# A hybrid decoder layer on eight cores: softmax sums in groups of 12, 12 and 16 tiles, matmuls during the first loads, gate values in five parts, another order ahead of head 0

### Which function is being tuned?

```python
x, mem: (2, 4096, 2048), (2, 256, 2048)
q_a, k_a, v_a, z_a, u_g, v_g, z_g, q_c, z_c, g_logit = split(x @ w_in)
y_a = moba_attention(q_a, k_a, v_a) * silu(z_a)   # 8 heads of 128, blocks of 256 keys:
                                                  # the 3 best past blocks and the own one, causal
u, v = gelu(u_g), layer_norm(gelu(v_g))
y_g = u * (tril(w_s) @ v + b_s) * silu(z_g)       # 8 groups, chunks of 128 positions
y_c = memory_attention(q_c, mem @ w_mem_k, mem @ w_mem_v) * silu(z_c)
merged = sum(sigmoid(g_logit[i]) * (y_i @ w_branch_i))
out = layer_norm(alpha * x + merged @ w_out)
```

### What does the change do?

Four things. The sums are made after tiles 11, 23 and 39 of a head in place of each fourth, and `pT` has 16 buffers in place of 8. TensorE runs 48 matmuls of ones by ones, 128 columns each, before it waits for the first load. The gate values are made in five parts, of pairs 0, 1-2, 3-4, 5-6 and 7, and the loads are ordered for that. Ahead of head 0 the projections `zg` and `u` and the mixing come before `z`.

```diff
+GROUP_ENDS = (11, 23, 39)
+def group_of(ui):
+    return sum(ui > end for end in GROUP_ENDS)
+WARM = 48
...
-        pT = [P(32 + i, 512) for i in range(8)]
+        pT = [P(kb, 512) for kb in (*range(28, 40), *range(18, 22))]
+        NP = len(pT)
...
-        W += [("z", 0, wA[24]), ("zg", 0, wA[48]), ("u", 0, wA[32])]
+        W += [("zg", 0, wA[48]), ("u", 0, wA[32]), ("z", 0, wA[24])]
...
+        VG_PARTS = [(0,), (1, 2), (3, 4), (5, 6), (7,)]
...
-            for i in range(1, 8):
-                h.dma_start(out=xT[:, 2 * i:2 * i + 2, :], in_=xo[i])...
-                load_vg(0, i + 1, 2 * i, 2 * i + 2)
-                load_vg(1, i, 2 * i, 2 * i + 2)
+            for pairs in VG_PARTS[1:]:
+                for i in pairs:
+                    h.dma_start(out=xT[:, 2 * i:2 * i + 2, :], in_=xo[i])...
+                    load_vg(0, i + 1, 2 * i, 2 * i + 2)
+                for i in pairs:
+                    load_vg(1, i, 2 * i, 2 * i + 2)
...
+            e.wait_ge(dve_c, "ones")
+            for i in range(WARM):
+                h.matmul(PS[7][:, 0:128], lhsT=onesb[:], rhs=onesb[:], start=True, stop=True)
...
-            for four in range(4):
-                for i in (2 * four, 2 * four + 1):
+            for part, pairs in enumerate(VG_PARTS):
+                k0, k1 = 2 * pairs[0], 2 * pairs[-1] + 1
+                for i in pairs:
...
-            proj(ALL8, "z", 0, 0)
-            proj(ALL8, "z", 0, 1)
             proj(ALL8, "zg", 0, 0)
             proj(ALL8, "zg", 0, 1)
             proj(ALL8, "u", 0, 0)
+            mix(ALL8, 0)
             proj(ALL8, "u", 0, 1)
-            mix(ALL8, 0)
+            proj(ALL8, "z", 0, 0)
+            proj(ALL8, "z", 0, 1)
...
-                if ui % 4 == 3:
-                    sums(hd, ui // 4)
+                if ui in GROUP_ENDS:
+                    sums(hd, GROUP_ENDS.index(ui))
...
+            def sums(hd, group):
+                u0, u1 = GROUP_ENDS[group - 1] + 1 if group else 0, GROUP_ENDS[group]
...
+                for four in range(u0, u1 + 1, 4):
+                    for n in range(4):
+                        for j in range(4):
...
+                            i = h.matmul(PS[2][32 * j:32 * j + 32, x0 - base:x1 - base], lhsT=onesb[:, 0:32], rhs=p[:, c:c + x1 - x0],
+                                         start=four == FIRST[half] and n == 0, stop=four + 3 == LAST[half] and (g is None or n == len(parts) - 1))
+                i.then_inc(pe_att.handle, pe_att.up("pv", hd, group))
...
-                    if k >= 8:
-                        e.wait_ge(pe_att, "pv", (k - 8) // NU, (k - 8) % NU // 4)
+                    if k >= NP:
+                        e.wait_ge(pe_att, "pv", (k - NP) // NU, group_of((k - NP) % NU))
...
-            for half in range(2):
-                e.wait_ge(st_v[0][half], 6)
-            gated("z", 0, sz[0], AF.Silu)
             e.wait_ge(st_k[0], 6)
             e.wait_ge(st_k[1], 7)
             gated("zg", 0, szg, AF.Silu)
             gated("u", 0, gu, AF.Gelu_apprx_tanh)
+            for half in range(2):
+                e.wait_ge(st_v[0][half], 6)
+            gated("z", 0, sz[0], AF.Silu)
```

More of the change, by code:

```diff
@@ L299, in pool_program @@
             load_vg(1, 0, 0, 2)
-            for i in range(1, 8):
-                h.dma_start(out=xT[:, 2 * i:2 * i + 2, :], in_=xo[i]).then_inc(l_xo[i + 1].handle, l_xo[i + 1].up(by=16))
-                load_vg(0, i + 1, 2 * i, 2 * i + 2)
-                load_vg(1, i, 2 * i, 2 * i + 2)
+            for pairs in VG_PARTS[1:]:
+                for i in pairs:
+                    h.dma_start(out=xT[:, 2 * i:2 * i + 2, :], in_=xo[i]).then_inc(l_xo[i + 1].handle, l_xo[i + 1].up(by=16))
+                    load_vg(0, i + 1, 2 * i, 2 * i + 2)
+                for i in pairs:
+                    load_vg(1, i, 2 * i, 2 * i + 2)
             e.wait_ge(l_vg[1][6])
@@ L309, in pool_program @@
             for half in range(2):
-                e.wait_ge(pe_proj, "vg", 3, 7, half)
+                e.wait_ge(pe_proj, "vg", 4, 7, half)
                 for j in range(2):
@@ L334, in pool_program @@
                     stream(("mk", g - 1), ("mv", g - 1))
-            stream(("q", 0), ("mk", 7), ("mv", 7), ("z", 0), ("zg", 0), ("u", 0))
+            stream(("q", 0), ("mk", 7), ("mv", 7), ("zg", 0), ("u", 0), ("z", 0))
             for hd in range(1, 8):
@@ L360, in pool_program @@
                     e.wait_ge(dve_fin, 7, 1, "y")
-                    e.wait_ge(pe_att, "pv", 7, NU // 4 - 1)
+                    e.wait_ge(pe_att, "pv", 7, group_of(NU - 1))
                     load_wbr(0)
@@ L463, in sp_program @@
                     if hd >= 1:
-                        e.wait_ge(pe_att, "pv", hd - 1, NU // 4 - 1)
+                        e.wait_ge(pe_att, "pv", hd - 1, group_of(NU - 1))
                     load_kt(nxt)
@@ L506, in pe_program, with vg_bank @@
             e = Engine(h)
-            def vg_bank(four, tt, half):
-                who = (act_vg, tt, half) if four == 0 else (dve_vg, four, tt, half)
-                return banks.take(e, ALL8, ("vg", four, tt, half), who)
-            for four in range(4):
-                for i in (2 * four, 2 * four + 1):
+            e.wait_ge(dve_c, "ones")
+            for i in range(WARM):
+                h.matmul(PS[7][:, 0:128], lhsT=onesb[:], rhs=onesb[:], start=True, stop=True)
+            def vg_bank(part, tt, half):
+                who = (act_vg, tt, half) if part == 0 else (dve_vg, part, tt, half)
+                return banks.take(e, ALL8, ("vg", part, tt, half), who)
+            for part, pairs in enumerate(VG_PARTS):
+                k0, k1 = 2 * pairs[0], 2 * pairs[-1] + 1
+                for i in pairs:
                     for ks in ([(0,), (1,)] if i == 0 else [(2 * i, 2 * i + 1)]):
@@ L520, in pe_program @@
                         for tt in range(8):
-                            if ks[0] == 4 * four:
-                                vg_bank(four, tt, 0)
+                            if ks[0] == k0:
+                                vg_bank(part, tt, 0)
                             for kc in ks:
[L524 to L527, removed]
+                                m = h.matmul(PS[tt][:, :], lhsT=xT[:, kc, tt * 128:(tt + 1) * 128], rhs=wB[:, 0, kc, :], start=kc == k0, stop=kc == k1)
+                            if ks[-1] == k1:
+                                m.then_inc(pe_proj.handle, pe_proj.up("vg", part, tt, 0))
+                for i in pairs:
                     e.wait_ge(l_vg[1][i])
                 for tt in range(8):
[L530 to L533, removed]
+                    vg_bank(part, tt, 1)
+                    for kc in range(k0, k1 + 1):
+                        m = h.matmul(PS[tt][:, :], lhsT=xT[:, kc, tt * 128:(tt + 1) * 128], rhs=wB[:, 1, kc, :], start=kc == k0, stop=kc == k1)
+                    m.then_inc(pe_proj.handle, pe_proj.up("vg", part, tt, 1))
             for hd in range(8):
@@ L656, in pv @@
                 first, last = ui == FIRST[half], ui == LAST[half]
-                p, base = pT[(hd * NU + ui) % 8], 512 * half
+                p, base = pT[(hd * NU + ui) % NP], 512 * half
                 c = 0
@@ L662, in pv @@
                     c += x1 - x0
-                if ui % 4 == 3:
-                    sums(hd, ui // 4)
[L666 to L670, removed]
-                    banks.take(e, (2,), ("d", hd, half), (dve_fin, hd, half, "d"))
[L672 to L684, removed]
@@ new lines, in pv @@
+                if ui in GROUP_ENDS:
+                    sums(hd, GROUP_ENDS.index(ui))
+            def sums(hd, group):
+                u0, u1 = GROUP_ENDS[group - 1] + 1 if group else 0, GROUP_ENDS[group]
+                half = UNITS[u0][0]
+                base = 512 * half
+                if u0 == FIRST[half]:
+                    banks.take(e, (2,), ("d", hd, half), (dve_fin, hd, half, "d"))
+                for four in range(u0, u1 + 1, 4):
+                    for n in range(4):
+                        for j in range(4):
+                            _, g, parts = UNITS[four + j]
+                            if g is None and n == 0:
+                                x0, x1, c = base, base + 512, 0
+                            elif g is not None and n < len(parts):
+                                x0, x1, c = parts[n][1], parts[n][2], sum(b - a for _, a, b in parts[:n])
+                            else:
+                                continue
+                            p = pT[(hd * NU + four + j) % NP]
+                            i = h.matmul(PS[2][32 * j:32 * j + 32, x0 - base:x1 - base], lhsT=onesb[:, 0:32], rhs=p[:, c:c + x1 - x0],
+                                         start=four == FIRST[half] and n == 0, stop=four + 3 == LAST[half] and (g is None or n == len(parts) - 1))
+                i.then_inc(pe_att.handle, pe_att.up("pv", hd, group))
@@ L797, in act_program @@
                     v = gv[:, tt, half * 512:(half + 1) * 512]
-                    e.wait_ge(dve_vg, 3, tt, half)
```

(21 more changed lines are left out.)

### What does the profiler show before the change?

The page is one execution under the profiler, slowest core; times in us unless marked ns, Lnnn a source line. Parts: engine busy times, 40 slices in busy tenths (PEclk is TensorE's granted clock), DMA queues, the critical chain, the costliest instruction groups (busy, mean ns, idle before and its releaser), DMA issues.

```text
span 1694.1 us, 23763 instructions; the slowest of 8 cores (1686.4 to 1694.1 us)
## 1 busy us (share of the span) xinstructions
PE 1650.2 (97%) x8500; PEld 795.4 (47%) x8648; DVE 623.4 (37%) x1186; ACT 403.0 (24%) x691; POOL 115.0 (7%) x221
## 2 busy tenths in 40 slices
PE   6999999999999899999999999999999999999997
PEld 2444555555555444444444444444444444444443
DVE  1773121111112255555455435421221221311587
ACT  2210100000100355666555522401111011011000
POOL 3100000000000000000000010011010110100000
PEclk9999999999999999999999999999999999999999
DMA  9997254444473766577576462446657484541931
GB/s 135 156 188 121 85 98 83 84 92 89 92 131 67 165 132 153 131 165 161 110 170 142 79 100 40 84 77 99 101 88 117 69 132 74 80 77 39 262 145 76
DMA packets 80721, 190.07 MB, mean 112 GB/s; under 512 B 12704, under 2 KB 42016, under 8 KB 74720
## 3 DMA queue, kind: packets, MB, share of 16 engines
q0 software_dynamic: 31248, 110.18, 41.2%
q1 hardware_dynamic: 49360, 78.36, 16.1%
HBM read 273.09 MB, written 25.59 MB: 176 GB/s over the span
## 4 chain that ended last, share of the span: by engine, by line
PE 89%; DMA 6%; DVE 1%; issue 1%; ACT 1%; POOL 1%; SPq 0%; DVEq 0%; ACTq 0%; POOLq 0%
PE ps L566 36%; PE ps L764 10%; PE ps L621 10%; PE ps L606 9%; PE ps L774 6%; PE ps L550 3%; PE ps L542 3%; PE ps L646 3%; PE ps L661 3%; DMA R_MG<-wBvg 2%; PE ps L614 2%; DMA R_MG<-v_scr 1%; PE ps L682 1%; DMA R_P<-wmv 1%; ACT R_P L881 1%
## 5 line engine op out<-in xcount | busy, mean ns | idle before, releaser
L566 PE MATMUL ps<-R_XT,R_P 128*128 128x512 bf16 x2991 | 695.1, 380 | 7.4 <-DVE R_P L1121 3.0
L566 PEld LDWEIGHTS ps<-R_XT,R_P 128*128 128x128 bf16 x3072 | 298.0, 98 | 348.8 <-issue 11.4
L881 ACT ACTIVATE R_P<-ps 128x512 bf16<-128x512 f32 (+2 forms) x320 | 162.0, 557 | 36.6 <-PE ps L646 31.5
L764 PE MATMUL ps<-R_Y,R_P 128*128 128x512 bf16 x752 | 167.4, 379 | 0.8
L606 PE MATMUL ps<-R_P,R_Y 128*128 128x384 bf16 x1024 | 167.7, 326 | 0.0
L621 PE MATMUL ps<-R_MG,R_P 128*128 128x512 bf16 x751 | 165.9, 379 | 0.9
L916 ACT ACTIVATE R_P<-ps 128x512 f32<-128x512 f32 x96 | 57.3, 597 | 418.4 <-PE ps L566 399.5
L1266 DVE TENSOR_TENSOR rden<-ps,R_P 128x512 f32<-128x512 f32 x32 | 22.1, 691 | 320.0 <-PE ps L764 298.6
L1158 DVE TENSOR_TENSOR R_P<-R_P 128x512 bf16<-128x512 bf16 (+2 forms) x336 | 117.8, 374 | 46.5 <-ACT R_P L881 39.4
L606 PEld LDWEIGHTS ps<-R_P,R_Y 128*128 128x128 bf16 x1024 | 100.2, 98 | 67.1
L764 PEld LDWEIGHTS ps<-R_Y,R_P 128*128 128x128 bf16 x768 | 75.1, 98 | 90.9 <-issue 0.5
(11 more groups left out here) (122 smaller groups left out, 1103.5 us busy)
## 6 DMA issues: line engine op xcount, KB each, us to landing
R_P<-wA POOLq DMA_DIRECT2D x96, 512.0 KB, 6.1
R_P<-xc POOLq DMA_DIRECT2D x8, 1536.0 KB, 14.9
R_P<-wbr POOLq DMA_DIRECT2D x48, 256.0 KB, 4.7
R_MG<-kT_scr SPq DMA_DIRECT2D x8, 1024.0 KB, 6.7
R_MG<-v_scr SPq DMA_DIRECT2D x8, 1024.0 KB, 11.3
kT_scr<-R_P SPq DMA_DIRECT2D x8, 768.0 KB, 3.8
v_scr<-R_P SPq DMA_DIRECT2D x16, 384.0 KB, 3.0
R_Y<-wA POOLq DMA_DIRECT2D x8, 512.0 KB, 20.8
```

The lines of the kernel that those rows point to most:

```text
L566: i = h.matmul(PS[bank_of[name]][:, :], lhsT=ws[sl][:, kc, :], rhs=xT[:, kc, half * 512:(half + 1) * 512], start=kc == 0, stop=kc == 15)
L764: i = h.matmul(PS[b][:, :], lhsT=wbr_sb[fc % 2][br][:, kc, :], rhs=Y[:, br * 8 + kc, half * 512:(half + 1) * 512], start=kc == 0, stop=kc ...
L881: h.activation(out=pT[k % 8][:, 0:w], in_=PS[banks.of("s", hd, ui)][:, 0:w], func=AF.Exp, scale=SCALE_A).then_inc(act_exp.handle, act_exp. ...
```

### How fast was the old version?

| | before |
|---|---|
| median of the runs | 1699.79 us |
| profiled execution, its own time | 1695.69 us |
| its span (slowest core; others from 1686.4) | 1694.1 us |
| TensorE matmul (PE) busy | 1650.2 us, 97% |
| VectorE (DVE), ScalarE (ACT) busy | 623.4 us, 403.0 us |
| PE waits for the loads of `wBvg` | 14.6 us in 4 waits, 8.9 the longest |
| PE busy, 0 to 10, 10 to 20, 20 to 30 us | 1.06, 5.14, 9.95 us |
| PE busy, 500 to 700, 700 to 900 us | 192.65, 196.34 us |
| last matmul of the gate values, next stage's first | 73.7 us |
| addition of a part (L967, VectorE), 128x512 | 682 ns, 48 of them |
| granted TensorE clock, mean of a core | 0.994 to 0.998 of 2.4 GHz |

### Did it help?

Run time went down by 0.57%.

The changed kernel takes 1689.2 us (median of 6 runs, the fastest 1686.72), the one before 1698.95 us beside it (6 runs). The ratio is 0.9943, 95% interval 0.993 to 0.9955: 10 us less, some 0.6%. The profiled execution took 1689.36 us, its slowest core 1687.8 us.

What follows compares the result with a forecast made beforehand. The prediction took TensorE as the bound, busy 1650.2 of the 1694.1 us span. Its terms, 11 + 4 + 1 = 16 us, led from 1699.8 to about 1684; it expected 1685 us, between 1675 and 1697.

Steps and rivals of the forecast that it cites:

- The sums, 56 x 0.2 = 11 us: Softmax sums on TensorE: entering the narrow tiling 3 times a head, not 10, in 8 heads saves 11 us.
- The price of a switch: Entering and leaving the narrow 32-column tiling on TensorE costs 0.2 us: an isolated set takes 0.64 us instead of 0.43.
- so no new wait is expected: In the sums: each exponential waiting for a buffer follows a score issued after that burst, so no wait is added.
- The first stage, 4 us: Start of the kernel: warming up and a first part of one pair end it near 69.8 us, not 73.7.
- some 7 us a pair: First stage: loads and matmuls each take some 7 us per pair of chunks; this gave its end near 69.8 us.
- The 16 additional additions on VectorE: First stage: five parts add 16 additions of 0.68 us each on VectorE, which hardly show.
- Ahead of head 0, 1 us: Before head 0: the 3.0 us mixing wait goes, but most turns into waiting for the value load; 1 us gained.
- The way to the other side: Strongest contrary case: sets do not overlap, losing the 11 us, and TensorE stalls some 5 us: 1705 us; no chance given.

### Why the prediction came out right in the whole and wrong in its largest term

The forecast was 1685 us (1675 to 1697), 16 us less than before: 11 from the softmax sums, 4 from matmuls and a first part of one pair in the first stage, 1 from the new order ahead of head 0. Measured were 1689.2 us, 10 us less (ratio 0.9943, 0.993 to 0.9955). One profiled execution of each kernel gives 8.4 us less in the mean of the eight cores: 3.5 from the start to the first key matmul (the first stage), 2.6 from there to the first value matmul of head 0, 2.3 from there to the last sum of head 7 (the attention), nothing behind it. That the time fell within the range says little for the reasoning, as the range was wide: with nothing at all from the sums the same reckoning gives 1695 us, which lies in it too. And two misses partly cancel: the sums gave 9 us less than counted, the part ahead of head 0 gave 1.6 more.

**The main cause of the measured outcome.** The change is 10 us faster through three gains of 2 to 4 us each. It is not 16 us faster because the attention gave 2.3 us where 11 were counted. The switches between 128- and 32-column matmuls were saved as counted, but TensorE then ran into VectorE and ScalarE, for which it had hardly waited before. Both were shown by taking their work out of the way:

| attention, mean of cores 3 and 7, us | sums after each fourth tile | after tiles 11, 23 and 39 of 40, counted from 0 | worth |
|---|---|---|---|
| all else as in the change | 369.8 | 367.3 | 2.5 |
| VectorE's choice of the next head's blocks moved behind the last mask | 363.5 | 358.7 | 4.8 |
| that, and exponentials of half width in heads 1 to 7 | 363.4 | 354.2 | 9.2 |

The 369.8 us in the first line are both the kernel before and the changed one with that part undone. Half the exponentials' width leaves out work, so the last line is a test of the limit and no kernel to use.

**The sums, 56 x 0.2 = 11 us.** The price of a switch was right: 0.21 us, from three sets that took 1.26 us apart and take 0.84 us together. The step that failed is the next one, "so no new wait is expected". It looked at the buffers of the exponentials alone, and there indeed none came: on core 5 ScalarE waited for no set of sums in the attention. It did not ask how fast ScalarE and VectorE can deliver tiles once TensorE asks for them faster. Between the last 18 scores of a head stands no projection, and a tile of 512 columns takes TensorE 0.43 us. ScalarE needs more: with VectorE's choice moved away it took 5.24 us for twelve tiles that take TensorE 4.3 us. And VectorE does, between its masks, the eight MAX8 and five other operations that choose the next head's blocks, and inverts sums. Before the change the switches lay in this stretch and hid the shortage. After it the waits for masks rose from 1.9 to 6.7 us on one core (600 to 950 us), and further short gaps do not show as waits at all. One can see this in the profile of before, at the end of head 3 on core 5 (stretch, its length, busy time and count of PE, PEld, DVE, ACT and POOL, PEclk, DMA share, GB/s):

```profile
746.00:751.00 5.00, 4.52 (x34) 2.42 (x35) 4.41 (x23) 2.42 (x6) 0.00 (x0) 1.00 0.31 66
```

VectorE was busy 4.41 of 5 us here, while the page gives it 37% over the span.

The Trainium skill, "TensorEngine Tiling (Array Packing)", section "Key Properties", says that a change of tiling mode, not of tile alone, drains the engine. The trace agrees: 0.31 us in place of 0.22 us into the narrow tiling, and no such step among the 12 narrow matmuls in a row, which took 0.76 us.

**The first stage, 4 us.** Predicted to end at 69.8 us on core 6, measured 70.0 there and 69.6 in the mean of all cores (before 73.1). Its main step, that loads and matmuls take alike some 7 us a pair and the gap before the second pair can be filled, was right. The 3.5 us are of one execution; in the seven profiles taken with this first stage it ended at 69.6 to 71.0 us in the mean of the cores, 2.1 to 3.5 us earlier than before. The 48 matmuls of ones did only part of their work: on four cores (0, 3, 5, 7) the first load came 1.2 to 1.6 us behind them and its eight matmuls took 1.89 us, full clock; on core 2 it came 2.4 us behind them and the clock fell during it; on cores 1, 4 and 6 it came 3.3 to 4.0 us behind them and found a slower clock (eight took 3.19 us on core 6; on core 1 the granted clock stood at 0.50, the 1.2 GHz level). How the 3.5 us divide between these matmuls and the five parts was not tried. The 16 additional additions on VectorE hardly showed, as predicted: TensorE waited once for an addition, 0.3 us on core 5.

**Ahead of head 0, 1 us.** Measured 2.6 us in the mean. The prediction said that the 3.0 us wait for the mixing goes away and that most of it comes back as a longer wait for the load of the values. That wait is indeed longer: 1.0 us on the slowest core of the profile before, 4.7 on that of the profile after, between which this part gave only 0.3 us, 512.1 against 511.8. But the term was sized by one core of one execution, and the load lands earlier or later in each. In the two profiles with the old order the first value matmul came 508.3 and 508.8 us behind the first key matmul on the four earliest cores, and 510.8 and 511.5 us on the four latest; in the six with the new order 505.1 to 505.2 and 507.8 to 509.8 us. So the early cores gained their 3 us whole, and the late ones kept 1 to 3.7 us. With the old order put back alone the kernel took 1694.88 us (ratio to the kernel before 0.9967, where the change has 0.9943), some 4 us more, and that is more than these stretches show; how much of it is the order's is open. The 3.0 us wait also had a price beyond itself: on the slowest core before, the four matmuls behind it took 1.12 us and the next four 1.91 us instead of 1.03 us each.

**The way to the other side** (sets that do not overlap, and 5 us of stalls from the smaller parts, giving 1705 us) did not come about in either half: the sets overlap, for the copies and additions of the parts TensorE waited at most twice a core, 0.3 to 0.8 us each, and for the key weights not at all.

### What carries over to other kernels?

When TensorE is busy 97% of the span and a cost on it is taken away, price what the other engines need per tile in that very stretch, by their rows there and not by their share of the span: here ScalarE needed 5.24 us for tiles of 4.3 us, which the removed cost had covered. Work that nobody waits for soon belongs behind the work somebody waits for now: moving thirteen small VectorE operations by a few microseconds gave 8.6 us in the attention, where the whole change to the sums gave 2.5. A wait that is removed just ahead of a load can come back as a wait for the load; look at every core, and at more than one execution, before sizing it by the slowest core of one.

### What did the runs show of the hardware?

- Here entering 32-column matmuls from 128-column ones and leaving them cost 0.21 us together; 12 such matmuls of 512 columns in a row, four side by side, took 0.76 us, the way back out included.
- After an idle time of 3.95 us in the first 10 us TensorE's granted clock stood at 0.50 of 2.4 GHz on core 1; after one of 2.41 us on core 2 it was 0.63 in the mean of 9.4 to 12.4 us; after one of 1.64 us on core 3 it still stood at 1.00. In head 0 an idle time of 4.67 us on core 1 had the clock at 0.52 in the following 3 us (stretch, its length, PE busy (x), PEclk, DMA share, GB/s):

```profile
577.00:582.00 5.00, 0.33 (x4) 0.95 1.03 180
582.00:585.00 3.00, 3.00 (x12) 0.52 0.76 184
```

The Trainium skill, "TensorE: Matmul & The Clock Gate", section "What's actually happening", says that the throttled state is the default and activity releases it. The starts agree. On every core the matmuls of ones began 0.107 us apart, half the pace of 0.056 us that those of cores 1, 4 and 6 reached before they ended. After the long idle time these three cores were back at half the pace for the first load, 0.427 us from start to start at 512 columns; there the 48 matmuls bought little or no clock. On cores 3, 5 and 7 the ones kept 0.107 us to their end, and 1.3 to 1.6 us later the first load ran at 0.215 us.
- The cores fall into two groups, though all run the same program on equal shares: in the profile after, cores 0, 3, 5 and 7 end at 1678.2 to 1679.0 us, the others at 1684.9 to 1687.8 us. Most of the difference is the wait for the value load of head 0 (none on the first, 1.5 to 4.7 us on the others) with the half clock behind it, and waits for loads before it. The slowest core, which the metric takes, is of the second group. Which cores these are is not fixed: core 1 had no such wait before.
